# TensorE's program in aligned 16 KB blocks with prefetch hints, the encoder memory loaded once, and mask and closing norm's rows loaded as single rows

## What was changed

TensorE's matmuls and transposes are counted in instruction slots. Where the next would pass slot 236 of a block of 256, the program branches to a new block at an aligned address; the branch is always taken, and a hint that names it stands at the head of the block before. The plain copy of the memory is no longer loaded: TensorE transposes the other copy behind the scores, and ScalarE and VectorE split it from PSUM. The mask comes as one row at the start and is spread over the partitions by three matmuls with a column of ones; the rows of the closing norm come in one load and are spread by two matmuls each in the first two feed-forward segments, and read from PSUM by ScalarE. New semaphores, small tiles and a memset of the row of ones are left out of the diff below.

```diff
--- before.py
+++ after.py
@@ -168,12 +170,14 @@
 
 PREP_STEPS = 25
 WARM = 18
+PAGE = 236
+PAGE_FIRST = 90
 
 
 COLS = 64
 
 
-def build(nc, xt, memt, memn, stream, gates, params, rows, masks, out):
+def build(nc, xt, memt, stream, gates, params, rows, masks, out):
     with ExitStack() as ctx:
         def sb(name, shape, dt=F32):
             return ctx.enter_context(nc.sbuf_tensor(name, shape, dt))
...
@@ -223,10 +228,12 @@
             u = t1("u", [P, 2, S])
             u_hi = t1("u_hi", [P, S], F32R)
             u_lo = t1("u_lo", [P, S], F32R)
-            mask = t1("mask", [P, 2 * S + 1])
+            mask = t1("mask", [P, 2 * S])
             t_r = t1("t_r", [P, S])
             t_i = t1("t_i", [P, S])
-            dec = t1("dec", [P, 2, S])
+            dec_room = t1("dec_room", [P, 2 * S + 1])
+            dec = dec_room[:, 0:2 * S].rearrange("p (i s) -> p i s", i=2)
+            mask_row = dec_room[0:1, :]
             decsq = t1("decsq", [P, S])
             mult = t1("mult", [P, 2, S])
             binp = t1("binp", [P, 2, S])
...
@@ -246,7 +253,6 @@
             def t2(name, shape, dt=F32):
                 return region.enter_context(nc.sbuf_tensor(name, list(shape), dt))
             mem_t = t2("mem_t", [P, KC, NM])
-            mem_n = t2("mem_n", [P, NM // P, D])
             mt_hi = t2("mt_hi", [P, KC, NM], F32R)
             mt_lo = t2("mt_lo", [P, KC, NM], F32R)
             mn_hi = t2("mn_hi", [P, NM // P, D], F32R)
...
@@ -394,8 +409,9 @@
             return ps[:, bank, 0:n * WIN].rearrange("p (k t) -> p k t", t=WIN)[:, :, tok]
 
 
-        MEM = ((mt_hi, mem_t, memt_loaded), (mn_hi, mem_n, memn_loaded))
-        MEM_LO = (mt_lo, mn_lo)
+        def memn_part(t, i):
+
+            return t[:, i % 2, i // 2 * HALF:(i // 2 + 1) * HALF]
 
         def half_mem(t, h):
             n = t.shape[1] // 2
...
@@ -490,7 +506,33 @@
 
         @block.tensor
         def _(pe):
-            mm = nc.tensor.matmul
+            page = {"slots": PAGE_FIRST, "n": 0, "hint": nc.tensor.mark_branch_hint_location()}
+            none = ctx.enter_context(nc.tensor.register("page_reg"))
+            nc.tensor.reg_mov(none, 0)
+
+            def turn_page():
+
+                n = page["n"] = page["n"] + 1
+                nc.tensor.br_lt(none, 1, on_true=f"pe_page{n}", on_false=f"pe_gap{n}").branch_hint(page["hint"])
+                with nc.body(f"pe_gap{n}", valid_engines=[nc.tensor.engine]):
+                    nc.tensor.addr_align(bass.FETCH_BLOCK_INSTRUCTIONS, max_nops=0)
+                    nc.tensor.br(f"pe_page{n}")
+                nc.switch_bb(f"pe_page{n}")
+                page["hint"] = nc.tensor.mark_branch_hint_location()
+                page["slots"] = 0
+
+            def room(slots):
+                if page["slots"] + slots > PAGE:
+                    turn_page()
+                page["slots"] += slots
+
+            def mm(o, w, t, start, stop):
+                room(2 if w.dtype == F32R else 4)
+                return nc.tensor.matmul(o, w, t, start=start, stop=stop)
+
+            def turn(o, t, eye):
+                room(4)
+                return nc.tensor.transpose(o, t, eye)
 
             def block_of(n, b):
                 return at_place("w", n)[:, b * P:(b + 1) * P]
...
@@ -533,6 +575,11 @@
             pe.wait_ge(ident_ready, 2)
             for _ in range(WARM):
                 mm(ps[:, 7, 0:P], ident[:, :], ident[:, :], start=True, stop=True)
+            pe.wait_ge(one_ready, 1)
+            pe.wait_ge(mask_loaded, 16)
+            for i, bank in enumerate(B_MASK):
+                mm(ps[:, bank, :], one_row[:, :], mask_row[:, i * S:(i + 1) * S], start=True, stop=True)
+            mm(ps[:, B_EDGE, 0:1], one_row[:, :], mask_row[:, 2 * S:2 * S + 1], start=True, stop=True).then_inc(mask_spread, 1)
 
 
             def window_tiles(what, c):
...
@@ -540,6 +587,8 @@
                 bank = (B_X if what == "short" else B_Y)[c % 2]
                 if (what, c) == ("short", 0):
                     pe.wait_ge(xw_ready, len(X_PIECES))
+                if (what, c) == ("gates", 0):
+                    pe.wait_ge(edge_ready, 2)
                 if c >= 2:
 
                     pe.wait_ge(*((x_read, c - 1) if what == "short" else (y_read, 3 * (c - 1))))
...
@@ -564,6 +613,9 @@
                 pe.wait_ge(ulo_ready, c + 1)
                 if c:
                     pe.wait_ge(ri_ready, 2 * c)
+                else:
+                    pe.wait_ge(mask_act, 1)
+                    pe.wait_ge(mask_dve, 1)
                 for bank, w in ((B_R, slice(0, P)), (B_I, slice(P, 2 * P))):
                     last = three(ps[:, bank, :], (gw_hi[:, c, w], gw_lo[:, c, w]), (u_hi[:, :], u_lo[:, :]), True, True)
                 last.then_inc(gates_done, 1)
...
@@ -654,17 +706,27 @@
                     last = three(ps[0:GR, B_S[g], 0:NM], (qt_hi[:, e, rows_g], qt_lo[:, e, rows_g]),
                                  (mt_hi[:, e, :], mt_lo[:, e, :]), e == 0, e == KC - 1)
                 last.then_inc(scores_done, 1)
+            for i, bank in enumerate(B_MN):
+                if bank == B_S[1]:
+                    pe.wait_ge(exp_ready, 2)
+                for j in range(4):
+                    last = turn(ps[:, bank, j * P:(j + 1) * P],
+                                               mem_t[:, i // 2 * 4 + j, i % 2 * P:(i % 2 + 1) * P], ident[:, :])
+                last.then_inc(mem_turned, 1)
             for g in range(NG):
                 pe.wait_ge(probs_ready, g + 1)
+                if B_T[g] == B_S[0]:
+                    pe.wait_ge(exp_ready, 1)
                 for m in range(NM // P):
-                    last = nc.tensor.transpose(ps[:, B_T[g], m * GR:(m + 1) * GR], probs[0:GR, g, m * P:(m + 1) * P],
+                    last = turn(ps[:, B_T[g], m * GR:(m + 1) * GR], probs[0:GR, g, m * P:(m + 1) * P],
                                                ident[0:GR, 0:GR])
                 last.then_inc(probs_turned, 1)
 
 
-            pe.wait_ge(memlo_ready, 4)
             pe.wait_ge(ptlo_ready, NG)
             for e in range(KC):
+                if e in (0, 2):
+                    pe.wait_ge(mnlo_ready, 2 + e)
                 cols = slice(e * P, (e + 1) * P)
                 for m in range(NM // P):
                     last = three(ps[:, B_Z[e], 0:ROWS], (mn_hi[:, m, cols], mn_lo[:, m, cols]), (pt_hi[:, m, :], pt_lo[:, m, :]),
...
@@ -709,6 +771,16 @@
                               start=True, stop=True)
                 last.then_inc(up_turned, 1)
 
+            def spread_row(r):
+
+                pe.wait_ge(rows_loaded, 16)
+                if r:
+                    pe.wait_ge(row_ready, r)
+                for h in range(2):
+                    last = mm(ps[h * OWN:(h + 1) * OWN, B_ROW, :], one_row[:, 0:OWN],
+                              ln_row[:, r * D + h * HALF:r * D + (h + 1) * HALF], start=True, stop=True)
+                last.then_inc(row_spread, 1)
+
             def residual():
 
                 pe.wait_ge(ident_scaled, 1)
...
@@ -746,6 +818,8 @@
                 if s == 0:
                     residual()
                 ffn_up(s)
+                if s < 2:
+                    spread_row(s)
                 if s == NSEG - 1:
                     ffn_up_turn(s)
                     ffn_down(s - 1)
...
@@ -846,13 +920,15 @@
                     act.wait_ge(gates_done, c)
                 fn(u_hi[:, :], u[:, c % 2, :], ACT.Copy).then_inc(uhi_ready, 1)
 
+            act.dma_start(mask_row[:, :], masks).then_inc(mask_loaded, 16)
+            act.wait_ge(mask_spread, 1)
+            fn(mask[:, 0:S], ps[:, B_MASK[0], :], ACT.Copy).then_inc(mask_act, 1)
             split_x(0)
             split_lru(0)
             for i in range(1, len(X_PIECES)):
                 split_x(i)
             split_lru(1)
             first_exp()
-            act.dma_start(mask[:, :], masks.broadcast_to([P, 2 * S + 1])).then_inc(mask_loaded, 16)
             first_tap(0)
             round_u(0)
             for c in range(KC):
...
@@ -876,7 +952,6 @@
 
             act.wait_ge(merged_ready, len(MERGED))
             act.dma_start(mem_t[:, :, :], memt).then_inc(memt_loaded, 16)
-            act.dma_start(mem_n[:, :, :], memn).then_inc(memn_loaded, 16)
 
             def layer_norm(i):
 
...
@@ -896,10 +971,9 @@
             fn(scrap[:, :], ident[:, 0:1], ACT.Sqrt)
             layer_norm(0)
             fn(scrap[:, :], ident[:, 0:1], ACT.Exp)
-            for i, (hi, raw, here) in enumerate(MEM):
-                act.wait_ge(here, 16)
-                for h in range(2):
-                    fn(half_mem(hi, h), half_mem(raw, h), ACT.Copy).then_inc(memhi_ready, 1)
+            act.wait_ge(memt_loaded, 16)
+            for h in range(2):
+                fn(half_mem(mt_hi, h), half_mem(mem_t, h), ACT.Copy).then_inc(memhi_ready, 1)
             for k in range(2):
                 act.wait_ge(tile_done, N_Q + 4 * k + 4)
                 c0 = 0 if k else FOLD
...
@@ -914,6 +988,9 @@
```

(55 more changed lines are left out.)

## What the kernel has to compute

```python
def rg_lru(u, w_r, b_r, w_i, b_i, lam):
    ...
    mult = jnp.sqrt(-jnp.expm1(2.0 * log_a))
    is_first = (jnp.arange(s) == 0)[None, :, None]
    mult = jnp.where(is_first, 1.0, mult)
    bterm = mult * (i * u.astype(jnp.float32))
    ...
def reference(x, mem, ...):
        proj = x @ w_in[l]
        lru_gate, lru_in, sc_b, sc_c, sc_h, g_lru, g_sc = jnp.split(proj, split_idx, axis=-1)
        u = causal_dwconv(lru_in, lru_conv_w[l]) + lru_conv_b[l]
        h = rg_lru(u, w_rgate[l], b_rgate[l], w_igate[l], b_igate[l], lru_lambda[l])
        y_lru = (jax.nn.gelu(lru_gate) * h) @ w_lru_out[l]
        y_sc = (sc_b * causal_dwconv(sc_c * sc_h, sc_conv_w[l])) @ w_sc_out[l]
        merged = (jax.nn.sigmoid(g_lru + b_merge[l, 0]) * y_lru
                  + jax.nn.sigmoid(g_sc + b_merge[l, 1]) * y_sc)
        x = layer_norm(DN_ALPHA * x + merged @ w_mix_out[l], ln1_g[l], ln1_b[l])

        q = (x @ w_q[l]).reshape(bsz, s, N_XHEADS, XHEAD_DIM)
        k = (mem @ w_k[l]).reshape(bsz, n_mem, N_XHEADS, XHEAD_DIM)
        v = (mem @ w_v[l]).reshape(bsz, n_mem, N_XHEADS, XHEAD_DIM)
        scores = jnp.einsum('bshd,bmhd->bhsm', q, k).astype(jnp.float32) * (XHEAD_DIM ** -0.5)
        probs = jax.nn.softmax(scores, axis=-1).astype(v.dtype)
        att = jnp.einsum('bhsm,bmhd->bshd', probs, v).reshape(bsz, s, D_MODEL)
        x = layer_norm(DN_ALPHA * x + att @ w_xo[l], ln2_g[l], ln2_b[l])

        gate = causal_dwconv(x @ w_ffn_gate[l], ffn_conv_w[l]) + ffn_conv_b[l]
        ffn = (jax.nn.gelu(gate) * (x @ w_ffn_up[l])) @ w_ffn_down[l]
        x = layer_norm(DN_ALPHA * x + ffn, ln3_g[l], ln3_b[l])
```

## Where the time went without the edit

| what | value |
|---|---|
| time, median of 3 runs | 341.33 us (338.58 to 344.16) |
| span of the profiled execution, slowest core | 340.8 us (cores 334.3 to 340.8) |
| PE busy / weight load / DVE / ACT | 290.1 / 242.2 / 142.9 / 128.4 us |
| moved by DMA | 103.83 MB, mean 305 GB/s |
| busy share of the 16 DMA engines, 30 to 300 us | 0.99 to 1.00 in each stretch of 30 us |
| instruction queue q8 | 38 packets, 0.62 MB, 0.7% of the engines' span |
| chain that ended last | PE 77%, issue 10%, DMA 6% |
| one feed-forward segment on the chain (12 weight tiles) | 271.79 to 286.03 us, and again 286.03 to 300.27 |
| a run of 128 matmuls of line 505, and the idle time behind it | 4.00 us and 2.74 (from 119.76), 4.00 and 2.74 (132.92), 4.00 and 3.29 (147.18), 4.00 and 3.02 (154.47) |
| last chain pieces | matmuls of line 724 from 325.15 for 8.59 us (64 records, 8 weight tiles), end of span at 340.8 |

### One profiled run, no edit

The page is one execution under the profiler, slowest core; times in us unless marked ns, Lnnn a source line. Parts: engine busy times, 40 slices in busy tenths (PEclk is TensorE's granted clock), DMA queues, the critical chain, the costliest instruction groups (busy, mean ns, idle before and its releaser), DMA issues.

```text
span 340.8 us, 10745 instructions; the slowest of 8 cores (334.3 to 340.8 us)
## 1 busy us (share of the span) xinstructions
PE 290.1 (85%) x4882; PEld 242.2 (71%) x4882; DVE 142.9 (42%) x300; ACT 128.4 (38%) x237; POOL 12.9 (4%) x42
## 2 busy tenths in 40 slices
PE   7796979899979969655699697976999999999992
PEld 7585868798868868645699686975867668576561
DVE  3565437888884676711247223202424120211203
ACT  4524656867837467201028122120135120321220
POOL 0061000000000000000020000000200000000000
PEclk9999999999998999799959798998888888888886
DMA  7999999999999999999999999999999999999801
GB/s 195 310 299 307 341 313 327 330 330 317 331 322 322 322 323 333 316 317 336 333 319 327 315 328 336 317 325 322 328 299 342 320 330 339 331 313 318 290 32 31
DMA packets 28604, 103.83 MB, mean 305 GB/s; under 512 B 3216, under 2 KB 3344, under 8 KB 28304
## 3 DMA queue, kind: packets, MB, share of 16 engines
q1 hardware_dynamic: 27808, 100.01, 90.6%
q10 hardware_dynamic: 752, 3.15, 3.0%
HBM read 102.88 MB, written 0.26 MB: 303 GB/s over the span
## 4 chain that ended last, share of the span: by engine, by line
PE 77%; issue 10%; DMA 6%; SPq 2%; DVE 2%; ACT 1%; DVEq 0%
PE ps L505 39%; PE ps L724 8%; PE ps L699 7%; PE ps L519 6%; DMA ring<-in_stream 6%; PE ps L520 6%; PE ps L521 6%; PE ps L708 2%; SPq L469 1%; PE ps L597 1%; SPq L474 1%; PE ps L717 0%; PE ps L600 0%; DVE lw_lo L1000 0%; ACT lw_hi L794 0%
## 5 line engine op out<-in xcount | busy, mean ns | idle before, releaser
L505 PE MATMUL ps<-act,ring 128*64 128x68 f32 x1856 | 70.4, 241 | 19.9 <-issue 19.4
L505 PEld LDWEIGHTS ps<-act,ring 128*64 128x64 f32 x1856 | 67.5, 154 | 23.6 <-issue 22.0
L505 PE MATMUL ps<-xw,ring 128*64 128x68 f32 x1536 | 49.4, 225 | 9.2 <-issue 7.9
L505 PEld LDWEIGHTS ps<-xw,ring 128*64 128x64 f32 x1536 | 47.5, 138 | 12.7 <-issue 11.2
L519 PE MATMUL ps<-x_hi,lw_hi 128*128 128x512 f32 x64 | 25.4, 398 | 4.8 <-DVE lw_lo L1000 3.9
L520 PE MATMUL ps<-x_lo,lw_hi 128*128 128x512 f32 x64 | 25.0, 390 | 0.9 <-issue 0.9
L521 PE MATMUL ps<-x_hi,lw_lo 128*128 128x512 f32 x64 | 25.0, 390 | 0.0
L699 PE MATMUL ps<-ring,act 128*64 128x512 f32 x72 | 20.3, 699 | 0.0
L1032 DVE SCALAR_TENSOR_TENSOR u<-ps,par,u 128x511 f32<-128x511 f32 (+2 forms) x24 | 18.0, 749 | 3.4 <-ACT u L839 2.8
L519 PEld LDWEIGHTS ps<-x_hi,lw_hi 128*128 128x128 f32 x64 | 12.0, 188 | 9.0 <-DVE lw_lo L1000 3.0
L1233 DVE TENSOR_SCALAR gs<-gs,edge 128x8 f32<-128x8 f32 x6 | 1.4, 232 | 37.0 <-ACT gs L943 37.0
(11 more groups left out here) (198 smaller groups left out, 452.4 us busy)
## 6 DMA issues: line engine op xcount, KB each, us to landing
ring<-in_stream SPq DMA_DIRECT2D x154, 512.0 KB, 19.5
more<-in_stream SPq DMA_DIRECT2D x30, 512.0 KB, 18.8
ring<-in_xt SPq DMA_DIRECT2D x3, 512.0 KB, 7.6
ring<-in_gates SPq DMA_DIRECT2D x2, 512.0 KB, 17.7
mem_t<-in_memt ACTq DMA_DIRECT2D x1, 1024.0 KB, 11.4
mem_n<-in_memn ACTq DMA_DIRECT2D x1, 1024.0 KB, 14.8
mask<-in_masks ACTq DMA_DIRECT2D x1, 512.5 KB, 10.6
ring<-in_xt SPq DMA_DIRECT2D x2, 256.0 KB, 9.1
```

What stands on the lines that cost most here:

```text
L505: ins = mm(o[c:c + COLS], w[:, c:c + COLS], rhs, start=first, stop=last)
```

## Expected

With TensorE's chain cut to about 316 us, the weight stream binds: last weights near 317 us, then 1.1 us of down product and 7.1 us of closing norm make 325, called 328 with some ring loss; range 321 to 344.

## Timing with the edit

Slower: a run takes 7.0% more time than it did.

The kernel became slower: 365.12 us (median of 5 runs, 360.11 to 366.21) against 343.87 us before (5 runs, 338.58 to 344.17). The ratio is 1.0699, with a 95% interval from 1.0419 to 1.0979.

What follows compares the result with a forecast made beforehand.

Steps and rivals of the forecast that it cites:

- The pauses as waits for the program's next block: TensorE's chain: 2.7 to 3.3 us idle per 16 KB block, the next coming about 7 us after the last was entered.
- If the hints hide them, TensorE's own chain falls to 341 - 32 = 309 us: TensorE's whole chain: hints at block heads hide the 32.3 us of idle time in which it waited for no semaphore.
- TensorE's new work: On TensorE's chain: about 3 us for the mask, 2 to 3 for 16 transposes, 2 for norm's rows, giving about 316 us.
- The weight stream as the limit: Feed-forward segments: TensorE uses 443 GB/s against 313 to 330 arriving, so the stream binds; last weights land near 317 us.
- 6.4 us off it: Weight stream: leaving out 2.1 MB of loads at 325 GB/s saves 6.4 us.
- the condition: Feed-forward: with its chain shortened to about 316 us, TensorE would catch up with the weight stream, which then binds.
- The 2.1 MB: Loads left out: 1.05 MB of memory, 0.52 of mask and 0.52 of norm rows.
- The prediction's rival: Block borders: fetch delay lies behind full DMA queues, hints ask no earlier, all pauses stay; 346 us, slower by over 2% 0.12.

Runs made afterwards that it cites:

- the other part alone: The changed kernel without blocks and hints, keeping memory loaded once and mask and norm's rows as single rows: 356.62 us against 346.33 for the kernel before.
- half-filled blocks: The kernel before with only blocks and hints added, each block left after 118 slots and not 236: 479.29 us (one run).

## Review

### Why the prediction was wrong

The prediction was 328 us, with a range of 321 to 344; the kernel took 365.12 us against 343.87, 6.99% more.

**The pauses as waits for the program's next block: right.** The prediction took the idle pieces of 2.7 to 3.3 us behind 256 fast instructions for block fetches. In the trace of the kernel before, 96 of 100 pauses that end right behind a fetch packet fall on the same place in every 256 of TensorE's records, counted over all eight cores. When each block was left after 118 slots in place of 236, with the same matmuls, the issue idle rose from 43.5 to 132.9 us and the kernel took 479.29 us.

**"If the hints hide them, TensorE's own chain falls to 341 - 32 = 309 us": this step failed.** The hint stands at the head of a block and names the next block in memory. The program without hints asks for that block no later: from a block's head to its fetch packet the median was 4.25 us in the kernel before (304 blocks) and 4.04 us in the changed one (328). With the blocks but no hints the kernel took 359.75 us (351.82 to 365.27), with blocks and hints 363.21 us (360.67 to 368.37), so nothing was hidden. None of the 32 us came back: the idle time without a semaphore grew to 40.5 us (mean of the cores, 32.8 before).

**The main cause of the loss** is the blocks: alone, with all loads as before, they took 363.21 us against 346.33 for the kernel before on the same chip, and the whole change took 365.12. Between runs of the same kind that is 363.21 against 349.4 us, and 351.82 and 355.24 against 340.4 for blocks without hints, so of the 21 us some 13 to 14 are theirs. A block now holds 118 matmuls of the common kind and not 128, and 42 blocks are fetched and not 38. A fetch costs nothing where the block it runs behind holds slow work: one with LRU matmuls lasted 11.64 us. A block that holds only 68-column matmuls lasts 3.76 us, and the next comes 6.2 to 6.9 us after its start. Before, a block of 128 came 6.7 us after the other, now one of 118 after 6.6 us (medians of the blocks at full clock). Per matmul that is some 5% worse, so most of the loss lies not in the long runs of such matmuls (68.7 to 72.2 us) but in the mixer (98.1 to 105.8 us). There the short blocks fall whole into the 192 window matmuls between two LRU inputs in nearly every round: 6.5 pauses with 14.8 us and not 5 with 9.2. That the position of the borders does this was read from the traces; it was not tried by shifting them alone. Of the mixer's 7.7 us, 5.6 are pauses. The other 2.1 are matmul time (88.8 us busy before, 90.9 now), at a mean granted clock of 0.949 in place of 0.967: the clock fell to 1.2 GHz for a few us behind pauses, as in the block that took 5.06 us after 3.04 us of idle time. From 25 to 335 us a core's clock stood at that level for 28.1 us in the kernel before, 35.4 in the changed one and with the blocks alone, 26.6 with the other part alone, and 108 with half-filled blocks. An estimate from this: 7.3 us more at half the clock cost up to 3.6 us.

**Why a fetch takes so long** was not in the forecast. On idle DMA engines the packet starts 0.7 us after the block's head, under the full weight stream 4.0 us. With at most two weight loads under way it was 2.1 us. Then follow 1.0 us for the packet and 1.6 us until the block's first matmul (1.4 in the kernel before).

**TensorE's new work, 7 to 8 us: mask and transposes about right, the norm's rows not to be seen.** The forecast put 3 us down for the mask, 2 to 3 for the transposes and 2 for the rows, on a chain that it took to be shorter than the weight stream. The mask rows delay the first LRU input by 4.6 us and the second by 2.9 us, and the attention took 2.2 us longer in the changed kernel, since four transposed parts are split by VectorE ahead of the probabilities (2.42 us on the chain of the kernel without blocks). The norm's rows show no loss. With this part alone the kernel took 356.62 us (345.49 to 357.95) against 346.33; between runs of the same kind that is 345.49 against 340.4 and 357.17 against 349.4, so it cost 5 to 8 us and gained nothing.

**The weight stream as the limit, and 6.4 us off it: the condition never came.** The 2.1 MB went as said. But TensorE came later and not earlier, so the ring filled up and the stream stood idle; the DMA share from 210 to 240 us was 0.45 on the slowest core, where every stretch of 30 us of the kernel before, from 30 to 300 us, had 0.99 to 1.00. A shorter stream is worth nothing then. DMA engines at 0.99 say that the ring can still take loads, not that TensorE waits for them: its wait for weights was 1.3 us on the slowest core, so with the pauses kept, 2.1 MB less could give back no more than that there.

**The prediction's rival**, that a hint at the block's head asks no earlier, so that all pauses stay and shorter blocks add a few, was the mechanism. It was priced at 346 us and given little chance (0.12 for a kernel slower by over 2%). What it missed is that cores with a nearly full granted clock had been waiting for weights here and there (5.7 us on core 6, 3.5 of it at the up and down products, with a span of 336.2 us), and so ended close to the others, 334.3 to 340.8 us. Now at most 0.3 us of waiting for weights is left on any core, each core ends when its own TensorE does, and the spans lie from 342.6 us (clock 0.948) to 363.2 us (clock 0.863). The metric is the slowest. The median core reached its last matmul 12.7 us later (331.2 and 343.9 us), and the slowest 22.1 us later (335.2 and 357.3). Clock is in this too: at the residual the slowest core was already 23.6 us later and the mean only 17.5, and that core ran the two stretches before it at a granted clock of 0.77 and 0.72, where the slowest core of the kernel before had 0.91 and 0.88. How much of the spread comes from lost waiting and how much from clock is not shown; no run separates them.

### What to carry to other kernels

A prefetch hint gains something only if it asks for a block that would otherwise be asked for later. In this straight code the next block was asked for at each head already, and the packet's time behind the head, read in the trace before any change, would have said so. A pause is short or absent behind a block with slow work. Fewer instructions for the same work should mean fewer borders, which no run here tried. Fewer bulk loads under way let a fetch through earlier, but two at a time starved TensorE (474.04 us). Cutting blocks short multiplies the borders. And before bytes are cut for TensorE's work, look at who waits for whom: with 1.3 us of waiting for weights on the slowest core, 2 MB less were worth nothing.

### What the runs showed of the hardware

- A 16 KB program fetch of TensorE is served 0.7 us after the block's head with DMA engines under 100 GB/s, and 4.0 us after it at 320 GB/s and more, with 1.0 us for the packet in both. With 118 matmuls in a block and the stream full, block followed block after a median of 6.6 us at full granted clock and 6.8 us where part ran at the lower level.
- A taken branch to the next block showed hardly a cost beyond the fetch: from the packet's end to the first matmul it took 1.5 us without a hint and 1.6 us with one, 1.4 us where the program ran on without a branch. Filling the same gap with about 19 no-operations a block was dearer: 378.63 against 363.21 us.
- Two loads of 512 KB under way gave 217 GB/s, and a load landed a median of 4.7 us after its issue. The kernel before, with its long queue, moved 305 GB/s, and its loads took 19.5 us.
